# Expert lists as one-hot products kept in SBUF, the first gathers issued while routing, and the first loads in halves

**Trace summary.** The page is one execution under the profiler, slowest core; times in us unless marked ns, Lnnn a source line. Parts: engine busy times, 40 slices in busy tenths (PEclk is TensorE's granted clock), DMA queues, the critical chain, the costliest instruction groups (busy, mean ns, idle before and its releaser), DMA issues. The chain is left out here.

```text
span 2324.6 us, 34891 instructions
## 1 busy us (share of the span) xinstructions
PE 1778.2 (76%) x14276; PEld 1103.9 (47%) x14276; DVE 615.5 (26%) x1230; ACT 356.9 (15%) x656; POOL 318.2 (14%) x313
## 2 busy tenths in 40 slices
PE   5988881999779967349989489979449994899670
PEld 4776541555445544124433289924335553455340
DVE  3418531011101100250011867642301110011014
ACT  3115310100000000110004334410000000000002
POOL 0000012111111111110000432231211110111112
PEclk9999885999889988769999789979669997899895
DMA  5122116599989998232220001123558999699943
GB/s 198 71 98 87 55 54 252 196 382 416 417 325 386 416 417 333 95 109 72 73 77 3 14 13 31 31 77 127 193 191 331 401 416 415 251 410 417 405 164 128
DMA packets 122809, 496.50 MB, mean 214 GB/s; under 512 B 44705, under 2 KB 47009, under 8 KB 72346
## 3 DMA queue, kind: packets, MB, share of 16 engines
q1 hardware_dynamic: 100618, 477.31, 51.8%
q0 software_dynamic: 12672, 16.87, 2.1%
q10 hardware_dynamic: 9360, 0.07, 0.2%
HBM read 486.28 MB, written 30.97 MB: 223 GB/s over the span
## 5 line engine op out<-in xcount | busy, mean ns | idle before, releaser
L527 PE MATMUL psum_gate_e<-w_gate,x_T_e 128*64 128x256 f32 x2432 | 300.3, 405 | 0.0
L540 PE MATMUL psum_y_e<-w_down,u_T_e 128*64 128x512 f32 x1216 | 275.0, 596 | 29.3 <-issue 29.3
L527 PE MATMUL psum_up_e<-w_up,x_T_e 128*64 128x256 f32 x2432 | 274.8, 379 | 0.0
L527 PEld LDWEIGHTS psum_up_e<-w_up,x_T_e 128*64 128x64 f32 x2432 | 201.5, 137 | 87.4 <-issue 32.5
L527 PEld LDWEIGHTS psum_gate_e<-w_gate,x_T_e 128*64 128x64 f32 x2432 | 180.6, 146 | 101.8 <-issue 25.4
L519 PE MATMUL psum_xT_e<-ident,x_rows 128*128 128x128 f32 x304 | 65.2, 346 | 208.9 <-DMA x_rows<-h_dram,slot_rows 150.9
L609 ACT COPY x_T_e<-psum_xT_e 128x512 f32<-128x512 f32 x76 | 44.5, 586 | 890.0 <-PE psum_xT_e L519 504.5
L540 PEld LDWEIGHTS psum_y_e<-w_down,u_T_e 128*64 128x64 f32 x1216 | 92.2, 136 | 167.1 <-issue 165.7
L484 POOL DMA_INDIRECT y_dram<-y_e,slot_rows x76 | 76.6, 1008 | 608.2 <-DVE y_e L657 604.6
L519 PEld LDWEIGHTS psum_xT_e<-ident,x_rows 128*128 128x128 f32 x304 | 46.4, 212 | 237.3 <-DMA x_rows<-h_dram,slot_rows 158.3
L654 DVE COPY u_T_e<-psum_uT_e 128x256 f32<-128x256 f32 x76 | 32.3, 425 | 421.8 <-PE psum_uT_e L533 421.8
(11 more groups left out here) (288 smaller groups left out, 2277.6 us busy)
## 6 DMA issues: line engine op xcount, KB each, us to landing
w_gate<-in_moe_w_gate SPq DMA_DIRECT2D x64, 2048.0 KB, 17.8
w_up<-in_moe_w_up SPq DMA_DIRECT2D x64, 2048.0 KB, 21.5
w_down<-in_moe_w_down SPq DMA_DIRECT2D x64, 2048.0 KB, 16.3
w_rwkv<-in_odd_w_rkv SPq DMA_DIRECT2D x6, 2048.0 KB, 8.1
pair_c<-y_dram SPq DMA_DIRECT2D x8, 1024.0 KB, 7.9
w_gate<-in_even_w_in SPq DMA_DIRECT2D x3, 2048.0 KB, 7.9
w_up<-in_even_w_in SPq DMA_DIRECT2D x3, 2048.0 KB, 7.9
w_out<-in_even_w_out SPq DMA_DIRECT2D x1, 4096.0 KB, 20.4
```

The lines of the kernel that those rows point to most:

```text
L527: mm = nc.tensor.matmul(bank[c * SLOTS:(c + 1) * SLOTS, 0:HALF], x_T[i][:, q, half * SLOTS:(half + 1) * SLOTS], w[:, k, c * HALF:(c + 1) * ...
L540: mm = nc.tensor.matmul(psum_y[i][c * SLOTS:(c + 1) * SLOTS, :], u_T[i][:, q, half * SLOTS:(half + 1) * SLOTS], w[:, k, c * 512:(c + 1) * ...
```

**Timings so far.**

| | before |
|---|---|
| time, median of 3 | 2330.78 us |
| profiled execution, its own time | 2326.33 us |
| its span in the profile | 2324.6 us |
| TensorE busy | 1778.2 us (76%) |
| VectorE busy | 615.5 us (26%) |
| ScalarE busy | 356.9 us (15%) |
| GpSimd busy | 318.2 us (14%) |
| mean granted TensorE clock | 0.883 |
| moved by DMA | 496.50 MB, mean 214 GB/s |
| list loads `slot_rows<-table` | 72 on ScalarE's queue, 4 on SyncE's, 1.0 KB each |

**Task.**

```python
def route(h2, router_w, router_b):
    scores = jax.nn.sigmoid((h2 @ router_w).astype(jnp.float32))
    sel = scores + router_b
    grp_score = lax.top_k(sel.reshape(n, N_GROUPS, EXPERTS_PER_GROUP), 2)[0].sum(-1)
    best = jnp.argmax(grp_score, axis=-1)
    ...
    _, idx = lax.top_k(jnp.where(in_group, sel, -jnp.inf), TOP_K)
    gate = jnp.take_along_axis(scores, idx, axis=-1)
    return gate / gate.sum(-1, keepdims=True), idx

# moe_ffn: tokens are grouped by expert; for each expert e and its tokens xe
u = jax.nn.silu(xe @ w_gate[e]) * (xe @ w_up[e])      # 1024 -> 512
y = u @ w_down[e]                                     # 512 -> 1024
# out[token] = sum over its 2 experts of gate * y
```

**Patch.**

- The table in device memory is gone. For each of the eight sets of 128 entries, VectorE compares the slot with a row of slot numbers (a one-hot matrix of 128x256), GpSimd multiplies the one-hot choice of expert with the entry's token and output numbers, and sixteen TensorE products sum them into `lists`, which stays in SBUF (on chip). An offset (`nowhere`) makes unused slots point out of range.
- `moe_route` ends with the copies of the first four blocks' row numbers and their gathers. In `moe_experts` GpSimd reads the expert's number from `order` for each later position and copies its list out of `lists`; no list is loaded by DMA. (Lists past the second block are made only where an expert needs them.)
- `attention_project` loads x and each group of the projection's weights in two halves, converts them half by half, and does the first group's products in two halves of the contraction. Constants and two small inputs of the attention are loaded after the second group, the block that loaded them is gone, and the first expert's gate and up weights are loaded in `attention_heads` behind the bias and the output weights.

```diff
@@ -37,7 +37,8 @@
-NOWHERE = 1 << 20
+NOWHERE = 4096
+LIST_BLOCKS = SEQ // SLOTS
@@ -73,12 +74,11 @@
-    c["expert_base"] = np.tile(e * SEQ, (P, 1)).astype(np.float32)
+    c["slot_iota"] = np.tile(np.concatenate([b * SLOTS + i % SLOTS for b in range(2)]), (P, 1)).astype(np.float32)
+    c["nowhere"] = np.tile((NOWHERE + i // SLOTS)[:, None], (1, 2)).astype(np.float32)
 
     token = np.arange(SEQ).reshape(NT, P).T
-    c["entries"] = np.stack([np.stack([2 * token, 2 * (TOP_K * token + k), 2 * token + 1, 2 * (TOP_K * token + k) + 1], -1)
-                             for k in range(TOP_K)], 2).astype(np.uint32)
-    c["nowhere"] = np.full((P, 4 * N_EXPERTS * SEQ // P), NOWHERE, np.uint32)
+    c["entries"] = np.stack([np.stack([2 * token, 2 * (TOP_K * token + k)], -1) for k in range(TOP_K)], 2).astype(np.float32) - NOWHERE
...
@@ -239,9 +236,6 @@
         def _(sp):
             sp.dma_start(router_w[:], m.a["router_w"].rearrange("(k p) e -> p k e", p=P)).then_inc(router_loaded, 16)
             sp.dma_start(router_b[:], m.a["router_b"].partition_broadcast(P)).then_inc(router_loaded, 16)
-            sp.dma_start(nowhere[:], m.a["nowhere"]).then_inc(nowhere_loaded, 16)
-            sp.wait_ge(nowhere_loaded, 16)
-            sp.dma_start(m.table.rearrange("(p n) c -> p (n c)", p=P), nowhere[:]).then_inc(table_empty, 16)
             sp.dma_start(m.h_dram.rearrange("(t p) d -> p t d", p=P), m.stream[:]).then_inc(hidden_stored, 16)
 
             load_weight(sp, m, layer, "gate", 1, 1)
@@ -284,6 +278,13 @@
+            pe.wait_ge(entries_ready, 1)
+            for b in range(2):
+                for n in range(NT * TOP_K):
+                    pe.wait_ge(has_slot_ready, n + 1)
+                    last = nc.tensor.matmul(psum_list[:, b, :, :], has_slot[:, n, b * P:(b + 1) * P], m.chosen_entries[:, n, :, :],
+                                            start=(n == 0), stop=(n == NT * TOP_K - 1))
+            last.then_inc(list_summed, 1)
             pe.wait_ge(has_rank_ready, 1)
             nc.tensor.matmul(psum_order[0:2, 4:4 + N_EXPERTS], m.expert_column[:], has_rank[:], start=True, stop=True).then_inc(order_summed, 1)
@@ -344,18 +345,19 @@
             dve.wait_ge(rank_ready, 1)
-            c.link(nc.vector.tensor_tensor(slot_value[:], psum_rank[:, 0:NT, :], m.expert_base[:].unsqueeze(1).to_broadcast([P, NT, N_EXPERTS]), ALU.add))
+            nc.vector.tensor_tensor(over[:], psum_order[:, 0:1], m.expert_limit[:, 0:1], ALU.is_gt).then_inc(over_ready, 1)
             for k in range(TOP_K):
-                c.mark(nc.vector.tensor_tensor(product[:, :, k, :], chosen[:, :, k, :], slot_value[:], ALU.mult))
+                c.mark(nc.vector.tensor_tensor(product[:, :, k, :], chosen[:, :, k, :], psum_rank[:, 0:NT, :], ALU.mult))
             c.wait()
-            c.link(nc.vector.tensor_reduce(slot_f[:], product[:], AX.X, ALU.add))
-            nc.vector.tensor_copy(slot_u[:], slot_f[:]).then_inc(slots_ready, 1)
-
-            nc.vector.tensor_tensor(over[:], psum_order[:, 0:1], m.expert_limit[:, 0:1], ALU.is_gt).then_inc(over_ready, 1)
+            c.link(nc.vector.tensor_reduce(m.slot_of[:], product[:], AX.X, ALU.add))
+            for n in range(NT * TOP_K):
+                nc.vector.tensor_scalar(has_slot[:, n, :], m.slot_iota[:], m.slot_of[:, n // TOP_K, n % TOP_K:n % TOP_K + 1], None, ALU.is_equal).then_inc(has_slot_ready, 1)
             c.link(nc.vector.tensor_reduce(most_f[:], psum_rank[0:1, NT, :], AX.X, ALU.max))
             c.mark(nc.vector.tensor_scalar(most_f[:], most_f[:], -2.0 * SLOTS, 0.0, ALU.add, ALU.max))
             dve.wait_ge(over_summed, 1)
             c.link(nc.vector.tensor_copy(earlier_over[:], psum_order[:, 2:4]))
+            dve.wait_ge(list_summed, 1)
+            nc.vector.tensor_scalar(m.lists[:, 0:2, :, :], psum_list[:], m.nowhere[:, 0:1], None, ALU.add).then_inc(lists_ready, 1)
             c.mark(nc.vector.scalar_tensor_tensor(out=too_many[:], in0=earlier_over[0:1, 1:2], scalar=-float(N_DOUBLE), in1=most_f[:], op0=ALU.add, op1=ALU.max))
             c.link(nc.vector.scalar_tensor_tensor(out=rank_single[:], in0=earlier_over[:, 0:1], scalar=-1.0, in1=m.expert_shift[:, 0:1], op0=ALU.mult, op1=ALU.add))
             c.link(nc.vector.tensor_tensor(rank_single[:], rank_single[:], earlier_over[:, 1:2], ALU.add))
@@ -370,16 +372,26 @@
         def _(pool):
 
             for rows in m.x_rows:
-                pool.memset(rows[:], 0.0)
-            pool.wait_ge(table_empty, 16)
-            pool.wait_ge(slots_ready, 1)
-            for t in range(NT):
-                for k in range(TOP_K):
-                    nc.gpsimd.indirect_dma_start(
-                        m.table[:, :], bass.IndirectOffsetOnAxis(ap=slot_u[:, t, k:k + 1], axis=0),
-                        m.entries[:, t, k, :], None, bounds_check=N_EXPERTS * SEQ - 1, oob_is_err=False).then_inc(table_entry, 16)
-            pool.wait_ge(table_entry, 16 * NT * TOP_K)
+                pool.memset(rows[:], 0.0).then_inc(rows_empty, 1)
+            pool.wait_ge(chosen_ready, 1)
+            nc.gpsimd.tensor_tensor(m.chosen_entries[:], chosen[:].rearrange("p t k e -> p (t k) e").unsqueeze(3).to_broadcast([P, NT * TOP_K, N_EXPERTS, 2]),
+                                    m.entries[:].rearrange("p t k c -> p (t k) c").unsqueeze(2).to_broadcast([P, NT * TOP_K, N_EXPERTS, 2]),
+                                    ALU.mult).then_inc(entries_ready, 1)
+            pool.wait_ge(lists_ready, 1)
+            for n in range(X_RING):
+                nc.gpsimd.tensor_copy(m.slot_rows[:, n, :], m.lists[:, n % 2, n // 2, :]).then_inc(slots_copied, 1)
+            pool.wait_ge(rows_empty, X_RING)
+            pool.wait_ge(hidden_stored, 16)
+            for n in range(X_RING):
+                pool.wait_ge(slots_copied, n + 1)
+                gather_rows(nc, m, layer, n)
     clear_semaphores(nc, S)
+
+
+def gather_rows(nc, m, layer, n):
+
+    nc.gpsimd.indirect_dma_start(m.x_rows[n % X_RING][:], None, m.h_dram.rearrange("t (h d) -> (t h) d", h=2), bass.IndirectOffsetOnAxis(ap=m.slot_rows[:, n, 0:1], axis=0),
+                                 bounds_check=2 * SEQ - 1, oob_is_err=False).then_inc(m.x_gathered[layer][n % X_RING], 16)
 
 
 def load_weight(engine, m, layer, part, position, e):
@@ -436,12 +448,6 @@
-
-        def load_slots(engine, position):
-
-            e = expert_at(engine, position)
-            for b, n in enumerate(BLOCKS_OF[position]):
-                engine.dma_start(slots[:, n, :], lists[e * PER_EXPERT + b]).then_inc(slots_loaded[position], 16)
 
...
@@ -472,12 +476,11 @@
-            def gather(n, i, gathered):
-                pool.sem_inc(gathers_begun, 1)
-                nc.gpsimd.indirect_dma_start(x[i][:], None, hidden[:, :], bass.IndirectOffsetOnAxis(ap=slots[:, n, 0:1], axis=0),
-                                             bounds_check=2 * SEQ - 1, oob_is_err=False).then_inc(gathered, 16)
+            def copy_slots(n, b, e):
+                nc.gpsimd.tensor_copy(slots[:, n:n + 1, :], lists[:, bass.ds(b * N_EXPERTS + e, 1), :]).then_inc(slots_copied, 1)
...
             def gather_position(position):
-                pool.wait_ge(slots_loaded[position], 16 * len(BLOCKS_OF[position]))
+                e = expert_at(pool, position)
+                for b, n in enumerate(BLOCKS_OF[position]):
+                    copy_slots(n, b, e)
                 for n in BLOCKS_OF[position]:
-                    if n >= X_RING:
-                        pool.wait_ge(x_transposed, n - X_RING + 1)
-                    gather(n, n % X_RING, x_gathered[n % X_RING])
-
-            for position in range(3):
-                gather_position(position)
+                    pool.wait_ge(x_transposed, n - X_RING + 1)
+                    pool.wait_ge(slots_copied, n - X_RING + 1)
+                    pool.sem_inc(gathers_begun, 1)
+                    gather_rows(nc, m, layer, n)
+
+            gather_position(2)
             for position in range(N_EXPERTS):
                 if position + 3 < N_EXPERTS:
                     gather_position(position + 3)
@@ -625,14 +643,10 @@
-            for position in range(1, SLOTS_AHEAD):
-                load_slots(act, position)
             copy_x_of(0)
             copy_x_of(1)
             silu_of(0)
             for position in range(N_EXPERTS):
-                if position + SLOTS_AHEAD < N_EXPERTS:
-                    load_slots(act, position + SLOTS_AHEAD)
                 if position + 2 < N_EXPERTS:
                     copy_x_of(position + 2)
...
@@ -793,27 +815,36 @@
         @block.sync
         def _(sp):
+            x_in = m.a["x_T"].rearrange("(k p) t -> p k t", p=P)
             for g, col in enumerate(columns):
-                if g >= 2:
-
-                    sp.wait_ge(w_low_made, 2 * (g - 1))
-                sp.dma_start(w_raw[g % 2][:], w_in[:, :, col * 512:(col + 1) * 512]).then_inc(w_loaded[g % 2], 16)
-                if g == 0:
```

(141 more changed lines are left out.)

21 lines of the change are left out of this document (10 added, 11 removed).

**Outcome.** Run time went down by 6.6%.

The kernel takes 2175.61 us after the change (median of 4 runs, 2173.21 to 2177.70), against 2330.23 us before (median of 4): a ratio of 0.9338, 95% interval 0.9322 to 0.9354, or 154.6 us less. The forecast was 2270 us, with a range of 2250 to 2288 us.

What follows compares the result with a forecast made beforehand. The prediction took the weight stream, with full DMA engines, to set the end of the expert stage. It summed 12 us (start), 46 us (two seams) and 3 us (ScalarE) to 61 us less: 2270 us, range 2250 to 2288 us.

Steps and rivals of the forecast that it cites:

- The start, 12 us less from an earlier first load and half tiles: Start of the kernel: first load near 0.8 us, TensorE's first product at 13 us instead of 24.73 us, 12 us less.
- The seam, 23 us less in each layer: Between routing and experts: first gather about 374 us, first gate product 390 us instead of 413 us; twice, 46 us.
- GpSimd's added work for each position as the way to a slower kernel: Expert stages: register read, copy and wait delay gathers 1 us or more in 64 positions; near 2345 us; slower 0.015.
- Weights set the end: Late expert stage: DMA engines full (1.00, 405 GB/s), so weights set its end; the stream resumes 23 us earlier.
- a few us more, most of it hidden by the weights: Off the steady path of the experts: list loads no longer hold ScalarE up; 3 us in the sum.

**Why the forecast was wrong, and what made the kernel faster.**

The kernel became 154.6 us faster, and the main cause is that 72 small DMA loads are gone: the expert lists, 1 KB each as 128 rows of 8 bytes, which ScalarE issued while weights streamed at over 400 GB/s. Loads of that shape put back on ScalarE, with nothing waiting for them, cost 81.4 us; with the gathers waiting for them as before, 124 us, and then the stage from first gate product to combination takes 553.8 and 560.1 us, as it did before the change (553.5 and 562.8 us; after it 512.9 and 518.2 us). The same bytes in one row for each load, not awaited, cost 3 us. The chain has two branches. The issue of such a load held ScalarE for up to 35 us, so its copies of x and silus came late; and the list itself was late, so GpSimd waited for lists for 161 us in layer 0 and gathered late. By either TensorE stood still, and then the weight stream, since buffers come free only by products: in layer 0 SyncE waited 340.6 us for the products that free the down weights' buffers before the change, and 198.3 us after it. TensorE's mean granted clock in this stage was 0.93 before and 0.97 after; the runs do not tell its share from that of the waits.

The 81 and 124 us are not shares of the gain, as with these loads put back a layer takes 25 to 26 us from its first transposition to its first gate product, where the kernel before took 15.8 and 16.6 us. The share is read from the stages: 85.2 us of the 150.1 us by which the two traces differ, and with the late list loads back (128 rows, awaited) all but 2.4 us of them are lost again. The rest of the gain is 47.0 us at the seams between routing and experts, where the lists no longer go through device memory, 15.7 us ahead of the first router, and 2.2 us elsewhere.

Point by point:

- **The start, 12 us less from an earlier first load and half tiles.** Right: the first product of the projection starts at 13.20 us and not at 24.73 us, 11.5 us less. Another 4.2 us came by the router of layer 0, which the forecast did not count; VectorE had waited 6.71 us for the attention's small inputs, which are now loaded long before. No run has tested that part alone.
- **The seam, 23 us less in each layer.** Right, in its parts too. The sixteen products took 7.06 us (7 to 8 forecast), the eight comparisons 2.19 us (3 forecast), and from the router's load to the first gate product it is 53.8 and 53.7 us against 77.1 and 77.4 us, 23.3 and 23.7 us less. From the slots being known to the first gate product it took 24.2 us, as forecast, but there two small misses cancel: the first gather came after 9.3 us (8 forecast), and from the first transposition to the first gate product it was 6.6 us (8 forecast).
- **GpSimd's added work for each position as the way to a slower kernel.** It did not happen: the copies take 0.196 us in the median, and past the first transposition of each layer TensorE has no wait for a gather in its list of waits. The time of 2345 us named for it does not follow from its terms either: 1 us for each of 64 positions, with the earlier seam swallowed and the 12 us of the start kept, gives some 2383 us.
- **"Weights set the end", and the release of ScalarE worth "a few us more, most of it hidden by the weights", 3 us in the sum.** This is the step that failed: it measured 85.2 us in the two expert stages. The forecast read the whole stage from one window, 700 to 880 us, where the DMA engines are full (1.00, 405 GB/s). In layer 0 the stage ran from 413 to 966 us, and from 620 to 680 us TensorE was busy for 36.16 us of 60 at a granted clock of 0.74. The weights of 30 positions at 6.29 MB are 188.7 MB, 453 us at 417 GB/s; a stage of 553 us therefore had about 100 us in which the stream was not at full rate. That was a sign that something else held the stream up, though not its price: gathers and scatters included, the DMA engines moved 345 GB/s over the 553.5 us and 382 GB/s over the 513 us after the change, so that 95 us of such time became 43 us. The forecast had also seen ScalarE issue six list loads in 21.49 us at the seam, and took it for a cost of the entrance to the stage alone. The longest issue of a list load in the trace before took 34.6 us.

The Trainium skill, in "Perfetto Trace Analysis", section "DMA Instruction — HWDGE (DVE, Sync)", describes the issue of a DMA as it is profiled: it includes waiting for a descriptor generator that the issuing engines share, and the making of all descriptors. The traces agree that an issue can be long before its data moves, but waiting for the other engine is not what held the loads here: in the kernel before SyncE issued three weight loads in 0.37 us each while ScalarE spent 34.98 us on issuing two lists, and one-row loads took ScalarE at most 0.515 us under the same stream, also in the middle of an issue of SyncE that lasted 10.53 us. The Trainium skill's "DMA: Bandwidth & Descriptors", section "Issuing engines are not separate DMA queues", says that a second issuing engine "will only save the time on the sequencer it takes to initiate the DMA, which is usually small relative to the DMA itself". Here that time was not small: 35 us for 1 KB, and the measurement decides.

What stays open is why a load of 128 rows is held. The runs changed the rows (130 packets a load or 2) and the issuer; the number of DMA engines over which a load is spread, and the size of a packet, changed with the rows and were not varied by themselves. A long issue does not need small packets: in the kernel after, SyncE's loads of 2 MB, 256 packets of 8 KB each, take up to 10.65 us to issue late in the stage, where in the kernel before, whose stream ran less full, it was 2.41 us. Not measured alone either is the share of the seam's 23 us that is owed to issuing the first gathers inside the routing block.

**What to carry to other kernels.**

Read the duration of DMA issues on engines that compute, the longest as well as the median: here 1.03 us and 34.6 us for the same line. Loads of many few-byte rows are cheap in bytes and in DMA time (0.2% for 72 of them), and these 72 still cost 81 us with nobody waiting for their data, issued into a full stream; keep such tables on chip, or make them one row. And before a stage is called bound by its stream, divide its bytes by the best rate seen: 453 us of 553 us left room, of which the change took 41 us in this layer.

**What the runs showed of the hardware that was not expected.**

- The time to issue a load depends on its rows and on what else streams: the same 1 KB took 0.2 to 0.5 us in one row, and 0.5 to 35 us in 128 rows; the hold was seen with weights at about 400 GB/s.
- The stream of one engine's loads holds another engine's issue, but only the issuer stands still. ScalarE was held for up to 35 us while SyncE's weights streamed, and SyncE issued its 2 MB loads in 0.37 us meanwhile. With the small loads on SyncE, SyncE's gate loads took 7.9 us to issue in the median and up to 13.9 us (0.389 and 8.6 us without them), and the rate fell from 417 to 382 and 394 GB/s.
- Moving the same small loads from ScalarE to SyncE, nothing else changed, made the kernel before 69.9 us faster: here it was cheaper to hold the engine that only issues than the one that computes between issues.
